# Split products in place of native fp32 for the two merge projections of the S5 branch

### What does this kernel compute?

```python
h = rms_norm(x, norm_g)
proj = jnp.einsum('bsd,de->bse', h, w_in)
u_lru, u_s5, qkv_ret, q_nsa, kv_nsa, bg_nsa, gate_paths, merge = split_columns(proj, IN_SIZES)
...  # four mixers: RG-LRU, S5, retention, sparse attention
ys = ys * jax.nn.silu(gate_paths.reshape(bsz, s, N_BRANCH, BRANCH_W))
branch = jnp.einsum('bsnw,nwd->bsnd', ys, w_branch)
merged = jnp.sum(jax.nn.sigmoid(merge.reshape(bsz, s, N_BRANCH, d)) * branch, axis=2)
return x + jnp.einsum('bsd,de->bse', merged, w_out)
```

### What does the change do?

Two names leave the list of native chunks, so their eight units a layer become split units: ScalarE casts them, GpSimd subtracts, and TensorE does three fp32r products where it did one float32 product. A `raw` buffer of theirs is free again when GpSimd has read it, no longer when TensorE has.

```diff
-NATIVE = ("cmp", "u_lru", "ret_v", "nsa_kv", "gate_s5", "gate_lru", "merge_s5_0", "merge_s5_1")
+NATIVE = ("cmp", "u_lru", "ret_v", "nsa_kv", "gate_s5", "gate_lru")
 SPLIT_UNITS = [u for u in range(NU) if CHUNKS[UNITS[u][0]][0] not in NATIVE]
```

### Where does the old version spend its time?

How to read it: one execution, slowest core, us unless ns; L and a number is a source line. 1 busy time by engine, 2 the same in 40 slices (tenths; PEclk the granted TensorE clock), 3 DMA queues, 4 the chain that set the end, 5 groups by cost and what they waited for, 6 DMA issues and landing times. The chain is left out here.

```text
span 917.4 us, 11138 instructions
## 1 busy us (share of the span) xinstructions
PE 827.2 (90%) x4004; PEld 634.9 (69%) x4004; DVE 632.9 (69%) x937; ACT 345.4 (38%) x551; POOL 399.9 (44%) x166
## 2 busy tenths in 40 slices
PE   2999999985989899999959999999769898999995
PEld 2874665564878688888747647646659786888884
DVE  4897997799689562534269889978895976525342
ACT  4520211243554355454253111023327535554541
POOL 3200000396259676668430000006764685666872
PEclk9999999998899899999969999999889998999998
DMA  8375344565144545354244754245542353445551
GB/s 222 81 227 172 89 156 125 165 181 153 50 138 123 157 120 157 115 181 161 70 110 117 230 155 153 85 129 184 160 138 69 110 167 115 138 138 164 160 161 69
DMA packets 87509, 128.31 MB, mean 140 GB/s; under 512 B 22204, under 2 KB 32792, under 8 KB 87448
## 3 DMA queue, kind: packets, MB, share of 16 engines
q1 hardware_dynamic: 87448, 127.53, 46.4%
HBM read 126.46 MB, written 1.05 MB: 139 GB/s over the span
## 5 line engine op out<-in xcount | busy, mean ns | idle before, releaser
L559 POOL TENSOR_TENSOR w_lo<-raw,w_hi 128x1024 fp32r<-128x1024 f32 x152 | 393.2, 2617 | 483.4 <-ACT w_hi L575 452.5
L575 ACT ACTIVATE w_hi<-raw 128x1024 fp32r<-128x1024 f32 x152 | 155.0, 1050 | 95.1 <-DMA raw<-in_w_in 51.2
L1326 PE MATMUL proj<-w_hi,h_hi 128*128 128x512 f32 x416 | 167.8, 403 | 0.9 <-POOL w_lo L559 0.9
L1326 PE MATMUL proj<-w_hi,h_lo 128*128 128x512 f32 x416 | 163.3, 392 | 0.0
L1326 PE MATMUL proj<-w_lo,h_hi 128*128 128x512 f32 x416 | 163.2, 392 | 0.0
L1369 PE MATMUL proj<-raw,h_full 128*128 128x512 f32 (+1 forms) x320 | 129.4, 558 | 0.0
L1369 PEld LDWEIGHTS proj<-raw,h_full 128*128 128x128 f32 x320 | 59.5, 190 | 60.0 <-issue 56.0
L1326 PEld LDWEIGHTS proj<-w_hi,h_hi 128*128 128x128 f32 x416 | 79.0, 190 | 19.9 <-issue 3.4
L1326 PEld LDWEIGHTS proj<-w_hi,h_lo 128*128 128x128 f32 x416 | 78.7, 189 | 17.0
L1326 PEld LDWEIGHTS proj<-w_lo,h_hi 128*128 128x128 f32 x416 | 78.9, 190 | 15.6 <-issue 0.5
L1365 PE MATMUL proj<-h_full,raw 128*128 128x256 f32 x384 | 85.9, 382 | 0.0
(11 more groups left out here) (289 smaller groups left out, 1420.2 us busy)
## 6 DMA issues: line engine op xcount, KB each, us to landing
raw<-in_w_in SPq DMA_DIRECT2D x154, 512.0 KB, 3.6
raw<-in_w_branch SPq DMA_DIRECT2D x32, 512.0 KB, 3.7
raw<-in_w_out SPq DMA_DIRECT2D x16, 512.0 KB, 3.8
raw<-in_s_w_glu SPq DMA_DIRECT2D x8, 512.0 KB, 3.7
raw<-in_w_in SPq DMA_DIRECT2D x8, 256.0 KB, 2.8
merged<-in_nsa_ck_w SPq DMA_DIRECT2D x4, 512.0 KB, 5.3
mt<-in_nsa_ck_w SPq DMA_DIRECT2D x4, 512.0 KB, 7.2
merged<-in_nsa_cv_w SPq DMA_DIRECT2D x4, 512.0 KB, 5.5
```

The costliest lines, as they stand in the source:

```text
L559: nc.gpsimd.tensor_tensor(w_lo[:, s % N_SPLIT, 0:n * w], raw[:, u % N_RAW, 0:n * w], w_hi[:, s % N_SPLIT, 0:n * w].bitcast(f32), ALU.subtr ...
L575: i = nc.scalar.activation(out_, in_, func, **kw)
L1326: last = mm(dst, left[i], right[j], start=start and n == 0, stop=stop and n == 2, skip_group_check=True)
```

### What were the times without the change?

| | before |
|---|---|
| time, median of three | 921.2 us |
| the profiled execution: time, span | 919.15 us, 917.4 us |
| TensorE busy | 827.2 us (90%) |
| VectorE busy | 632.9 us (69%) |
| GpSimd busy | 399.9 us (44%) |
| ScalarE busy | 345.4 us (38%) |
| mean granted TensorE clock | 0.965 |

### Faster or slower?

The kernel now needs 2.7% more time.

| | before | after |
|---|---|---|
| time, median | 920.98 us | 947.0 us |
| ratio after / before | | 1.0267, 95% interval 1.0224 to 1.0311 |
| span of the profiled execution | 917.4 us | 945.5 us |
| TensorE busy | 827.2 us | 828.3 us |
| VectorE busy | 632.9 us | 673.3 us |

The kernel became 26 us slower. The top of the page after: busy times, and the digits of the 40 slices, now of 23.6 us each.

The account below looks back on a forecast made before the run. VectorE was taken to decide when TensorE may go on to the LRU products. Per layer 12 + 1 - 7 = 6 us later, 12 us in all: 921 + 12 = 933 us, range 919 to 946 us.

Parts of the forecast that it names:

- TensorE's gain: S5 scans: split products save 6.5 us a layer on TensorE, but alone only lengthen its wait for the LRU convolution.
- The cost per subtraction: S5 scans: each added GpSimd subtraction may delay VectorE by 2.05 us, 16 us a layer at most, estimated 12.
- The step that failed: Sum per layer at the LRU wait: 12 us from added subtractions plus 1 for casts minus 7 of waits, 6 later.
- absorbed waits: S5 scans: VectorE's waits for the state inputs, 7.3 us a layer, are absorbed and offset the added delays.
- ScalarE's casts: First merge chunk: casts waiting for loads come ahead of the LRU gate's evacuation, on which VectorE waits; 1 us added.

### Why was the prediction wrong in its size, and right in its direction?

The forecast was 933 us (919 to 946); measured were 947.0 us, 26 us slower instead of 12. The slowing was forecast, and so was its mechanism; the sum missed one part of it.

**The main cause.** The eight subtractions that the change gives GpSimd in each layer, 128x1024 and 2.4 to 2.9 us each, hold up VectorE's work in the S5 steps, and the subtractions behind them then meet more of that work too. VectorE decides when TensorE goes on to the LRU products. With native products and the same casts, the kernel took 922.75 us with the subtractions cut to 8 columns and 941.72 us with them whole: 19 us from them, and VectorE's busy time rose from 633.2 to 675.8 us. In the changed kernel itself, cutting them brought the time from 26 us above the kernel before to 8.7 above (930.82 us, against 922.09 on that chip).

**TensorE's gain: right that it does not come through.** The split products were said to save 6.5 us a layer that end in the wait for the LRU convolution. A half chunk did become shorter, 5.7 us instead of 7.1. Most of it ends in another wait than the one named: in the first layer TensorE waits 11.24 and 5.44 us for finished scans, where it never waited before, and 10.38 us for the convolution, where it waited 9.6. With the subtractions cut and the casts out of the way of an evacuation the kernel took 919.4 us, ratio 0.9989 (0.9972 to 1.0006), so even then nothing clear of zero was gained. No run had the quicker products alone.

**The cost per subtraction: right as a mechanism, and near in size.** The forecast took 2.05 us of delay for a VectorE operation that meets a subtraction, from a scan of 2.71 us beside one of 0.66. After, five subtractions in a row stood beside five operations of 2.75 to 2.89 us, which alone take 0.66 to 0.69. Cutting the eight added subtractions took VectorE's busy time in the first layer's stretch from 101.68 to 88.79 us, 12.9 us, and the operations beside these eight in the changed kernel are longer by the same 12.9 us in all; the forecast's estimate was 12. One reading was off, and nothing hangs on it: the scan did not end as the subtraction ended (177.61 us) but 0.54 us later (178.15).

**The step that failed: only the added subtractions were counted.** The sum for a layer was 12 us of holds and 1 us for ScalarE, less 7 us of absorbed waits: 6. Measured in the first layer: 19.2 us of holds less 6.5 us of absorbed waits, 12.7. The mis-sized term is the holds, which had nothing for the subtractions that were there before. Eleven of these, for `ret_q`, `ret_k` and part of `nsa_q`, lie ahead of the convolution in both kernels. Before, eight of them held a VectorE operation by about 2 us, and three fell on a wait or on reads of PSUM; after, all eleven held one. That is 17.0 us of holds before and 23.3 after, 6.3 more. When the first of them begins, VectorE is in the seventh S5 step (168.93 us) and not yet, as before, in the eighth (171.56): VectorE is late, and these subtractions are early. So they meet operations from SBUF where they had met PSUM reads and a wait. With the eight added ones cut, the same 6.3 us stay (88.79 against 82.49 us busy). The two parts make 12.9 + 6.3 = 19.2 us, and over both layers 28.0 us (673.3 to 645.3) and 12.4 us (645.3 to 632.9), the whole 40.4 us that VectorE is busier.

**The absorbed waits: right.** VectorE's idle time in that stretch went from 14.33 to 7.82 us, 6.5 against a forecast of 7. The two waits for the products that feed the scans, 7.3 us, are gone; the others grew by 0.8.

**ScalarE's casts: small here, larger once the rest is gone.** The forecast added 1 us a layer. The delay itself was larger: VectorE could start on the LRU gate at 151.50 us instead of 146.87. But VectorE came there late too, held by the first added subtractions, so its wait grew only from 3.48 to 3.65 us. Moving the cast that waits for a load behind the evacuation of that gate brought nothing clear of noise in the changed kernel (ratio 1.0271 against 1.0267). With the subtractions cut, the same move brought about 10 us, from 8.7 us above the kernel before to 1.2 below: whoever removes the first cost meets the second. Over both layers VectorE's waits for gates fell there by 7.7 us (27.8 to 20.1) and its busy time by 5.5 us (645.3 to 639.8); how the 10 us divide between the two was not taken apart.

**The clock: mostly a consequence, with a small cost that the forecast had not.** The granted clock in the stretch fell from 0.95 to 0.87. It does not explain the loss there: TensorE was waiting for VectorE in the changed kernel, and the kernel with native products and the subtractions, where no product was changed, lost 20 us too. Behind the LRU wait it costs something. TensorE's first 10 us there, before (granted clock 0.80) and after (0.69), with 54 and 45 products:

```profile
231.00:241.00 10.00, 10.00 (x54) 9.01 (x55) 4.99 (x12) 4.25 (x9) 0.00 (x0) 0.80 0.11 43
```

```profile
243.60:253.60 10.00, 9.96 (x45) 8.66 (x46) 5.06 (x12) 3.18 (x9) 0.00 (x0) 0.69 0.12 43
```

VectorE's next wait for TensorE is 7.40 us instead of 6.39. That is 1.0 of the 2.6 us of span that are lost outside the two stretches; no run separates the clock from the rest.

**What is held.** With two memsets in place of each subtraction the kernel took 921.95 us, ratio 1.0006, and two-input VectorE operations kept their 0.69 us beside them. The Trainium skill, "SBUF — State Buffer", section "Who interferes with whom", says that a VectorE instruction with two SBUF inputs contends with a GpSimd instruction that reads SBUF, and not with one that only writes it. The runs agree: 2.75 to 2.89 us beside subtractions, 0.69 beside memsets. The same section says that an instruction with at most one SBUF input, outside the two-port modes, does not contend. That agrees with the operations at L942 to L945, which read one input from PSUM and one from SBUF: in the kernel before, the four from 171.59 to 174.07 us kept 0.68 to 0.69 us beside a subtraction.

```profile
171.56 2.36 POOL L559 TENSOR_TENSOR w_lo<-raw,w_hi 128x1024 fp32r<-128x1024 f32 x1 [140.06 <-ACT w_hi L575]
...
171.59 0.69 DVE L942 TENSOR_TENSOR sc<-M,sc 128x512 f32<-128x512 f32 x1 [4.97 <-PE M L1326]
```

### What carries over to other kernels?

Work given to an engine that looks idle is charged to the engine that it holds up. Before moving work onto GpSimd, look at what VectorE does in those microseconds: here a two-input operation from SBUF that met a subtraction took 2.0 to 2.2 us longer, while operations with one input in PSUM were not held, and neither were two-input operations beside memsets.

Price the whole train behind the added work too. When added units shift two engines against each other, the units that follow meet other work than before; here that was a third of VectorE's extra time (6.3 of 19.2 us). A quicker product on TensorE brings little while its next wait ends on another engine.

### What did the runs show of the hardware that was not expected?

A scan or a two-input operation of 0.66 to 0.69 us takes 2.65 to 2.89 us when it starts beside a 128x1024 subtraction on GpSimd, and in a row of five subtractions one VectorE operation is held per subtraction. A single-input operation from SBUF is held too: a `TENSOR_SCALAR` of 512 columns took 2.49 us beside subtractions in the changed kernel and 1.25 us beside memsets, against 0.43 alone. VectorE's timeline of the changed kernel:

```profile
159.43 2.49 DVE L882 TENSOR_SCALAR sc<-sc 128x512 f32<-128x512 f32 x1
161.96 2.77 DVE L883 TENSOR_TENSOR sc<-sc 128x512 f32<-128x512 f32 x1
164.76 0.88 DVE L885 SCALAR_TENSOR_TENSOR sc<-const,small,sc 128x256 f32<-128x256 f32 x2
165.68 0.43 DVE L888 TENSOR_SCALAR sc<-sc 128x512 f32<-128x512 f32 x1
```

So a memset is not free for every operation: it spared those with two inputs and held this one.
